# The sample's rows in the mixer and the output projection of a streaming encoder step: other places, other banks, other order

### What is the reference?

```python
h = rms_norm(x, g_pre[l])
p = jnp.matmul(h, w_in[l]).astype(f32)
...                                     # ya: RG-LRU, yb: RWKV-7, yc: SSD, yd: HGRN2
y = jnp.matmul(jnp.concatenate([ya, yb, yc, yd], axis=-1).astype(x.dtype), w_out[l])
x = x + rms_norm(y, g_post[l])
hx = rms_norm(x, g_pre_x[l])
x = x + rms_norm(cross_attn(hx, mk[l], mv[l], mem_w_q[l], mem_w_o[l]), g_post_x[l])
```

### Which lines change?

1. Output pass: the sample's tile at the end is gone. Before the first prompt tile, TensorE multiplies the sample's gated outputs, which stay in SBUF in `gate_io0`, with the unsplit float32 w_out: 32 matmuls in four column tiles of 32, then `fold` adds the four partial sums after tile 0. VectorE's split of w_out writes where the raw weights lie and waits for these reads. The sample's norms run between the prompt tiles 1 and 2.
2. Mixer: the prompt's states are turned inside the sample's tile, the sample's right after its last state; each set is stored as it is ready. The last operations of the sample's tile work on its 32 columns alone.
3. Mixer: the nt scores go to banks 3 and 4 instead of 0 and 1, and the next tile's first inverse level no longer waits for their copy.
4. Mixer: the gate products y_hgrn and y_rwkv of a tile are made in the next tile, after bonus_v; the first two tiles on VectorE are outside its loop.

```diff
@@ mixer_pass: SyncE
+                sync.dma_start(gate_io[j][:, 0:4, TS:2 * TS], yt[1][0:4, :, :].rearrange("t p m -> p t m")).then_inc(lru_in, 16)
...
-            sync.wait_ge(*v_s.at("y_rwkv"))
-            sync.dma_start(yt[1][4:YT, :, :].rearrange("t p m -> p t m"), gate_io[PROMPT % NB][:, :, 0:TS]).then_inc(stored, 16)
-            sync.wait_ge(turned_out, 4)
...
+            for k, (s, state, turned) in enumerate(zip(states_out, states, turns)):
+                sync.wait_ge(turned_out, 2 * k + 2)
+                for src, dst in state_views(s, state[2], turned):
+                    n_out += 1
+                    sync.dma_start(dst, src).then_inc(states_stored, 16)
@@ mixer_pass: TensorE
-                scores(0, khat[j], j).then_inc(*pe_f.did("nt"))
+                scores(3, khat[j], j).then_inc(*pe_f.did("nt"))
...
                         if m == 2:
                             pe.wait_ge(*v_f.at(f"qi2_{k}_{rows[-1].start}", 1))
+                            if k:
+                                pe.wait_ge(*a_s.before())
...
                 pe.wait_ge(*g_f.at(f"u0{rows[-1].start}", 1))
-                pe.wait_ge(*v_f.at("nt_qt", 1))
-                pe.wait_ge(*a_s.before())
                 settle()
                 tu_level(2)
+                pe.wait_ge(*v_f.at("nt_qt", 1))
+                settle()
...
+                else:
+                    pe.wait_ge(*v_s.at("att"))
+                    pe.wait_ge(*a_s.at(f"hk_key{rows[-1].start}"))
+                    settle()
+                    turn_states(lambda k: (prompt[0][NCH % 2], prompt[1])[k][:, :, :], 3)
                 q_level(16)
...
+                else:
+                    pe.wait_ge(*v_s.at(f"wkv{NCH - 1}"))
+                    settle()
+                    turn_states(lambda k: (wkv[NCH % 2], state[1])[k][:, :, :], 5)
                 pe.wait_ge(*a_s.at("yd_copy"))
...
-            at_tile(TILES)
-            for s in back_steps:
-                pe.wait_ge(*s.before())
-                settle()
-            for n, (wkv, ssd_h, _) in enumerate(states):
-                turn_states(lambda k: (wkv[NCH % 2], ssd_h)[k][:, :, :], 2 * n)
@@ mixer_pass: VectorE
+            def finish(j, w):
+                bstt_l(gate_io[j][:, 8:12, w], yd[:, :, w], 0.5, gate_io[j][:, 8:12, w], MUL, MUL, "y_hgrn")
+                bstt_l(gate_io[j][:, 0:4, w], yb[:, :, w], 0.5, gate_io[j][:, 0:4, w], MUL, MUL, "y_rwkv")
...
                 btt(bv[:, :, :], four(0), rv[j], MUL, "bonus_v")
+                if earlier:
+                    v_l.iteration(i - 1)
+                    finish(1 - j, valid(True))
                 qi_level(8)
...
-                btt(yb[:, :, :], yb[:, :, :], bv[:, :, :], ADD, "yb_bonus")
-                bstt(gate_io[j][:, 8:12, :], yd[:, :, :], 0.5, gate_io[j][:, 8:12, :], MUL, MUL, "y_hgrn")
-                bown()
-                bstt(gate_io[j][:, 0:4, :], yb[:, :, :], 0.5, gate_io[j][:, 0:4, :], MUL, MUL, "y_rwkv")
+                btt(yb[:, :, w], yb[:, :, w], bv[:, :, w], ADD, "yb_bonus")
@@ out_pass: VectorE
             for k in range(YT):
                 vec.wait_ge(w_high_made, k + 1)
+                vec.wait_ge(raw_read, k // 4 + 1)
                 vec.tensor_tensor(w_low[:, k, :], w_raw[:, k, :], w_high[:, k, :].bitcast(F32), ALU.subtract).then_inc(w_low_made, 1)
...
-            tail(TILES, LAST, TILES // 2, TS)
@@ out_pass: TensorE
+            def sample_sums():
+                for g in range(YT // 4):
+                    for half in range(2):
+                        for q in range(4):
+                            k = 4 * g + q
+                            y = y_s[:, k, TS:2 * TS] if k < 4 else y_s[:, k - 4, 0:TS]
+                            last = pe.matmul(ps[q * TS:(q + 1) * TS, 4 + half, :], y, w_raw[:, k, half * BANK:(half + 1) * BANK],
+                                             start=g == 0, stop=g == YT // 4 - 1)
+                    last.then_inc(raw_read, 1)
+
+            sample_sums()
             mix(0, 0, True)
+            pe.wait_ge(fold_made, 1)
+            pe.wait_ge(part_made, 1)
+            for half in range(2):
+                last = pe.matmul(ps[0:TS, 6 + half, :], fold[:, :], part[:, half * BANK:(half + 1) * BANK], start=True, stop=True)
+            last.then_inc(folded, 1)
             mix(1, 1)
...
-            mix(TILES, LAST, False, TS)
```

More of the change, by code:

```diff
@@ L1223 @@
             'sa0_0', 'wkv_sum0', 'wkv0', 'h_smid1', 'h_decay1', 'h_states', 'rhs1_0', 'sa1_0', 'wkv_sum1',
-            'wkv1', 'yb_centred', 'yb_normed', 'yd_normed', 'yb_bonus', 'y_hgrn', 'y_rwkv',
+            'wkv1', 'yb_centred', 'yb_normed', 'yd_normed', 'yb_bonus',
+        ],
+        'vector_last': [
+            'y_hgrn', 'y_rwkv',
         ],
@@ L1402, in state_views, with mixer_pass @@
     return out
-def mixer_pass(nc, tag, T, TS, TT, L, pc, h_ends, r_ends, dts, yt, constants, states_out, ahead, ahead_in, top):
+def mixer_pass(nc, tag, T, TS, TT, L, pc, h_ends, r_ends, dts, yt, constants, states_out, ahead, ahead_in, top, gate_io0):
     NCH, NSUB = TT // L, L // SUB
@@ L1437, in mixer_pass @@
         ps = ctx.enter_context(nc.psum_tensor(f"{tag}_ps", [P, 8, BANK], F32))
+        gate_io = [gate_io0] + [sb(f"gate_io{j}", [P, 12, TT]) for j in range(1, NB)]
         xbc = [sb(f"xbc{j}", [P, 6, TT]) for j in range(NB)]
@@ L1442, in mixer_pass @@
         bneg, khat, rk, rv = ([x[:, 4 * n:4 * n + 4, :] for x in rw_in] for n in range(4))
-        gate_io = [sb(f"gate_io{j}", [P, 12, TT]) for j in range(NB)]
         hg_in = [sb(f"hg_in{j}", [P, 20, TT]) for j in range(NB)]
@@ L1500, in mixer_pass @@
         states_stored = sem("states_stored")
+        lru_in = sem("lru_in")
         padded = sem("padded")
@@ L1511, in mixer_pass @@
         back_steps = (pe_s, v_s, a_s, g_s)
+        v_l = Steps(sem("vector_last_steps"), "vector_last", table)
         pe_f = Steps(sem("pe_front_steps"), "pe_front", table)
@@ L1522, in mixer_pass, with valid @@
         assert PROMPT % NB == 0 and TS <= L // 2
+        def valid(more):
+            return slice(0, TT if more else TS)
         block = ctx.enter_context(nc.Block())
@@ L1607, in store @@
             def store(i, j):
-                sync.wait_ge(*v_s.at("y_rwkv"))
+                v_l.iteration(i)
+                sync.wait_ge(*v_l.at("y_rwkv"))
                 sync.wait_ge(*v_f.before())
@@ L1644, in _ @@
             store(i, i % NB)
-            at_tile(PROMPT)
-            sync.wait_ge(*v_s.at("y_rwkv"))
-            sync.dma_start(yt[1][4:YT, :, :].rearrange("t p m -> p t m"), gate_io[PROMPT % NB][:, :, 0:TS]).then_inc(stored, 16)
-            sync.wait_ge(turned_out, 4)
[L1649 to L1655, removed]
+            n_out = 0
+            for k, (s, state, turned) in enumerate(zip(states_out, states, turns)):
[3 more added lines that the diff above has]
+                    sync.dma_start(dst, src).then_inc(states_stored, 16)
+            sync.wait_ge(states_stored, 16 * n_out)
+            sync.wait_ge(stored, 16 * PROMPT)
+            sync.wait_ge(lru_in, 16)
             sync.wait_ge(ahead_in, 16 * len(ahead))
@@ L1720, in body @@
                 pool.wait_ge(*a_s.at("yd_copy"))
-                mul(g_s, yd[:, :, :], yd[:, :, :], bc(gains[:, 1, :], 2, TT), "yd_gain")
+                w = valid(more)
+                mul(g_s, yd[:, :, w], yd[:, :, w], bc(gains[:, 1, :], 2, w.stop), "yd_gain")
                 if more:
@@ L1811, in body @@
                     front_square()
+                w = valid(more)
                 act.wait_ge(*pe_s.at("h_out"))
-                b(yd2[:, :, :], tile_of(7), ACT.Square, "yd_square")
-                b(yd[:, :, :], tile_of(7), ACT.Copy, "yd_copy")
+                b(yd2[:, :, w], tile_of(7)[:, :, w], ACT.Square, "yd_square")
+                b(yd[:, :, w], tile_of(7)[:, :, w], ACT.Copy, "yd_copy")
                 if more:
@@ L2253, in front_inter, with front_yc @@
                 tt(yc2[:, :, :], four(4), e_acs[:, :, :], MUL, "yc_inter")
-            def front_yc(j, n):
+            def front_yc(j, n, w):
                 own()
@@ L2311, in head_nt @@
                 vec.wait_ge(*pe_f.at("nt"))
-                masked(0, nt_qt, "nt_qt")
+                masked(3, nt_qt, "nt_qt")
             def front():
@@ L2319, in front @@
                 front_inter()
-                front_yc(0, 0)
+                front_yc(0, 0, valid(True))
                 front_ssd_state(prompt)
@@ L2324, in front, with states_turned, body @@
                 head_nt()
-                front_norm(0)
-            def body(j, n, more, state, coming):
+                front_norm(0, valid(True))
+            _, _, bstt_l, _, _, _ = makers(v_l)
+            def finish(j, w):
+                bstt_l(gate_io[j][:, 8:12, w], yd[:, :, w], 0.5, gate_io[j][:, 8:12, w], MUL, MUL, "y_hgrn")
+                bstt_l(gate_io[j][:, 0:4, w], yb[:, :, w], 0.5, gate_io[j][:, 0:4, w], MUL, MUL, "y_rwkv")
+            def states_turned(n, bank):
```

(168 more changed lines are left out.)

39 lines of the change are left out of this document (20 added, 19 removed).

### Where does the old version spend its time?

One profiled execution on the slowest core, in us unless ns is written; L12 is line 12 of the kernel. 1 busy time (PEld: TensorE's weight loads), 2 busy tenths in 40 slices (PEclk: granted clock), 3 DMA queues, 4 the chain that ended last, 5 costly groups with the idle time before them and its releaser, 6 DMA issues. The chain is left out here.

```text
span 3368.7 us, 72837 instructions
## 1 busy us (share of the span) xinstructions
PE 3072.3 (91%) x31040; PEld 2688.0 (80%) x31040; DVE 1643.4 (49%) x2523; ACT 932.5 (28%) x1778; POOL 320.2 (10%) x326
## 2 busy tenths in 40 slices
PE   5999999999999998968888888888868999789998
PEld 5999899999999998447777777777756888568876
DVE  7576554566334443225565556555544233244443
ACT  3476534352122121002223222223222111221111
POOL 5000000000000001002131222213110000000000
PEclk9999999999999999989999999999999999899999
DMA  4011222232445223532323232323233333342221
GB/s 118 27 51 40 96 89 79 89 121 67 75 53 99 96 99 140 191 136 78 98 80 97 71 105 72 101 74 97 58 111 114 117 125 125 120 147 74 83 102 44
DMA packets 397644, 316.43 MB, mean 94 GB/s; under 512 B 91104, under 2 KB 365792, under 8 KB 396352
## 3 DMA queue, kind: packets, MB, share of 16 engines
q1 hardware_dynamic: 375088, 303.64, 30.9%
q0 software_dynamic: 2304, 8.39, 0.6%
q10 hardware_dynamic: 19984, 0.35, 0.3%
HBM read 191.97 MB, written 120.35 MB: 93 GB/s over the span
## 5 line engine op out<-in xcount | busy, mean ns | idle before, releaser
L1116 PE MATMUL in_ps<-in_hT_high,in_w_high 128*128 128x420 f32 x2080 | 752.9, 362 | 6.8 <-POOL in_hT_low L501 6.8
L1116 PE MATMUL in_ps<-in_hT_high,in_w_low 128*128 128x420 f32 x2080 | 736.3, 354 | 0.0
L1116 PE MATMUL in_ps<-in_hT_low,in_w_high 128*128 128x420 f32 x2080 | 736.1, 354 | 0.0
L1116 PEld LDWEIGHTS in_ps<-in_hT_high,in_w_high 128*128 128x128 f32 x2080 | 393.0, 189 | 32.3 <-issue 21.6
L1116 PEld LDWEIGHTS in_ps<-in_hT_low,in_w_high 128*128 128x128 f32 x2080 | 392.5, 189 | 13.1 <-issue 6.4
L1116 PEld LDWEIGHTS in_ps<-in_hT_high,in_w_low 128*128 128x128 f32 x2080 | 392.6, 189 | 7.4
L2783 PE MATMUL mixo_ps<-mixo_w_high,mixo_y_high 128*128 128x512 f32 (+1 forms) x544 | 170.3, 394 | 20.4 <-DVE mixo_w_low L2756 20.4
L2783 PE MATMUL mixo_ps<-mixo_w_low,mixo_y_high 128*128 128x512 f32 (+1 forms) x544 | 171.6, 396 | 0.0
L2783 PE MATMUL mixo_ps<-mixo_w_high,mixo_y_low 128*128 128x512 f32 (+1 forms) x544 | 170.4, 394 | 0.0
L1744 ACT ACTIVATE mixp_tu_inv<-mixp_ps 128x512 f32<-128x512 f32 (+1 forms) x170 | 94.4, 555 | 236.3 <-PE mixp_ps L1845 234.9
L2185 DVE TENSOR_TENSOR mixp_qi<-mixp_ps,mixc_eye 128x256 f32<-128x256 f32 x170 | 69.5, 421 | 184.2 <-PE mixp_ps L1845 181.8
(11 more groups left out here) (470 smaller groups left out, 5766.7 us busy)
## 6 DMA issues: line engine op xcount, KB each, us to landing
pc<-in_outs SPq DMA_DIRECT2D x270, 208.0 KB, 2.0
in_w_tile<-in_w_in_dram SPq DMA_DIRECT2D x52, 512.0 KB, 4.0
mixp_rw_in<-pc SPq DMA_DIRECT2D x16, 1024.0 KB, 5.4
mixo_y_in<-yt SPq DMA_DIRECT2D x16, 1024.0 KB, 6.2
mixp_gate_io<-pc SPq DMA_DIRECT2D x48, 256.0 KB, 2.8
mixp_hg_in<-pc SPq DMA_DIRECT2D x16, 768.0 KB, 4.6
yt<-mixp_gate_io SPq DMA_DIRECT2D x16, 768.0 KB, 4.4
pc<-in_full SPq DMA_DIRECT2D x8, 1040.0 KB, 6.2
```

What stands on the lines that cost most here:

```text
L1116: last = pe.matmul(o, left(a, k), right(b, k), start=p is passes[0], stop=p is passes[-1])
```

### How fast was the old version?

| what | value |
|---|---|
| median of 3 executions | 3361.99 us |
| lowest, highest | 3357.03, 3370.91 us |
| the profiled execution: its own time, span | 3370.41 us, 3368.7 us |
| mean granted TensorE clock | 0.972 |
| busy PE (TensorE matmul) | 3072.3 us, 91% |
| busy DVE (VectorE) | 1643.4 us, 49% |
| busy ACT (ScalarE) | 932.5 us, 28% |
| busy POOL (GpSimd) | 320.2 us, 10% |

### What was predicted before the run?

It took TensorE to bound the passes, and a chain through other engines three seams: mixer tiles, mixer's end, output projection's end. 21 + 15 + 20 - 1 = 55 us, 53 taken, gave 3309 us, range 3294 to 3328.

### What happened to the run time?

The kernel now needs 1.7% less time.

The changed kernel takes 3305.36 us (median; 3301.46 to 3309.62), the kernel before 3363.1 us (3357.03 to 3370.91): a ratio of 0.9827, 95% interval 0.9803 to 0.9851, or 57.7 us less. The profiled execution took 3306.56 us with a span of 3304.8 us and a mean granted clock of 0.975; PE was busy for 3050.5 us, DVE for 1653.0, ACT for 930.0, POOL for 325.4.

The account below looks back on a forecast made before the run.

Parts of the forecast that it names:

- the seams of the mixer's tiles: Between mixer tiles, TensorE starts 1.52 us late awaiting the nt copy; 1.37 us won at each of 16, about 21 us.
- the mixer's end: From last gate store to next pass's first load, 13.6 us of turning and storing states move into the sample's tile; net about 15 us.
- the end of the output pass: Of 24.5 us for the sample's product, tail and store, about 4 remain for the prompt's own store: 20 us won.
- the sample's work put elsewhere: In the output projection, the sample's products run while TensorE waits for the weights' split; the fold costs about 1 us.
- The reason given for 1.37 us: At mixer seams VectorE becomes the limit soon after the copy wait goes, so only its loss of 1.37 us counts.
- The 3.8 us for the sample's products: Output projection: 32 products in column tiles cost 3.8 us in the same shape elsewhere, perhaps twice that at the low clock.
- a way to a loss: w_out's split waits for the sample's reads; late products delay stores and loads 4 us a tile: 3372 us; slower 0.01.

### Why was the prediction right?

The prediction was a sum of four places: 21 us at the seams of the mixer's tiles, 15 at the mixer's end, 20 at the end of the output pass, less 1 for the sample's work put elsewhere; 55 us by the sum, 53 taken, 3309 us in all, against 57.7 us won and 3305.4 us measured. The main cause of the gain is that work for which the rest of the core waited, at the ends of two passes and at the seams between tiles, was moved to where others work anyway. The largest part is the sample's product, tail and store at the end of the output pass: put back alone, they cost 22.2 us. Put back alone, turning the states after the sample's tile cost 12.1 us, the nt scores in their old banks 12.6, and the gate products in their own tile 10.3. These four sum to 57.2 us; but each is uncertain by about 10 us (12 for the gate products, from the intervals of the two ratios), taken between the ratios in place of the medians they sum to 70, and the narrow operations of the sample's tile were not undone. So the near agreement with 57.7 is luck.

- The end of the output pass: right. Of the 24.5 us from the issue of the last prompt store to the next pass's first load the prediction left 4; 4.04 us remained, and with the sample put back alone it was 24.56 us again.
- The mixer's end: right in kind, 18.0 us in place of 15. Turning and storing the states between the last gate product and the next pass fell from 13.6 to 1.6 us, the tail before it from 10.7 to 6.7 with operations of a quarter of the width, and the sample's tile lost 2.0 us although the prompt's states are turned in it. With only the turning put back after the sample's tile, 8.5 of the 18.0 us were lost in the trace; how the other 9.5 divide was not tried.
- The seams: right in kind, wrong spread. The prediction took 1.37 us, what VectorE loses, at each of 16 seams (21.9 us, put down as 21). TensorE waited for the nt copy at 10 of them, 17.1 us in all, and in the changed kernel at none. In the traces a tile whose seam lies inside the loop's body got 3.1 us shorter (56.6 to 53.6, medians at the full clock), one that begins with a turn of the loop about 0.6 (57.52 to 56.96). At a turn TensorE stands still for about 3 us in both kernels, and the wait for the nt copy was hidden in that; it cost nothing there. The row from which the prediction worked showed a seam past the loop, and was taken for all. Altogether the seams won 28.0 us in one pair of traces in place of 21, with a scatter of about 4 us between traces of the same mixer. That the estimate came so near is partly luck: seams that won more than 1.37 us made up for turns that won less.
- The reason given for 1.37 us, that VectorE limits as soon as the copy no longer does, is shown inside the loop's body and past the loop. With the products put back alone, TensorE waits 1.51 us for VectorE in place of 0.31; with the scores put back alone it waits 1.67 us for the copy. Of the 3.1 us, these two waits account for 1.45 (1.76 before, 0.31 after). A gap of about 1.0 us later in such tiles, among the products of the HGRN input, which waits for nothing that the profile shows, is also gone. The prediction had no term for it. It stood in six of the seven tiles of the kernel before (0.95 to 1.24 us), and no gap of that size stood at that place with the products put back alone or with the scores put back alone; why is open.
- The cost of the sample's work: mis-sized, -3.1 us in place of -1. The fold took 1.90 us on TensorE, where 1 was estimated, though a fold of the same shape stood at 1.9 us in the trace of the kernel before; the second tile's products began 2.1 us later after the first's. The first tile's began 0.9 us later after the pass's first load (12.2 in place of 11.3 us), because VectorE got its data 7.4 us after that load's issue in place of 6.5; why the load took longer is open. The 3.8 us for the sample's products came from a row that counts 32; but a float32 matmul stands in these rows as two records (the fold's two matmuls as x4), so that row was for 16 matmuls. The 32 of the sample took 8.5 us. That cost nothing, since TensorE waited 3.68 us more for the split of the weights after it.
- The prediction named a way to a loss: the split of w_out waiting for the sample's reads, and the late products delaying stores and loads by 4 us a tile. It did not come about. TensorE's reads of the raw weights ended at 2489.2 us, before VectorE began the split at 2491.5, and the split took 18.25 us in both kernels. The later stores delayed no tile: TensorE's waits for loads in the stretch of the seams were 7.0 us before and 7.3 after, one each.

The four column tiles do run at once: the sample's 64 records fill 8.5 us; at the rate of the fold's four records, which go to one column tile in 1.90 us, they would take 30 us (an estimate). The Trainium skill, "TensorEngine Tiling (Array Packing)", section Key Properties, says that different tiles can load weights and multiply in parallel; this trace agrees.

The moved products met GpSimd. GpSimd adds the bonus bias at the same time, and the second product takes 1.52 us, against 0.67 for the one before it:

```profile
2441.52 1.35 POOL L1678 TENSOR_TENSOR mixp_bv<-mixp_bv,mixc_kvec 128x512 f32<-128x512 f32 x1 [2.76 <-DVE mixp_bv L2203]
```

GpSimd's addition is longer too, 1.42 us at the median, where each of the 17 in the kernel before took 1.04. The Trainium skill, "SBUF — State Buffer", section Who interferes with whom, says that a VectorE instruction with two SBUF inputs contends with a GpSimd instruction that reads SBUF. This trace agrees, the product ending 0.55 us after GpSimd's addition. VectorE stood idle before its next operation even so, 3.32 us there and 0.87 us in a tile inside the body, so no cost of it shows.

### What carries over to other kernels?

Look at the ends of passes for one engine that works while the others wait, and at each seam for the engine that limits next: a wait taken away is worth only the distance to the next one, and the second limit has to move along. In a loop, read a seam inside the body and one at its turn before multiplying, since a standstill at the turn can hide a wait, as it hid the nt copy here. Take a row's count as records: here one float32 matmul made two.

### What did the runs show of the hardware?

- At the seams where the loop turns, every second one in it, TensorE stood still for 2.8 to 3.9 us before the next tile's first matmul (six turns in each of six traces; 3.2 to 3.5 us in the kernel before). The trace calls it "issue" or names a GpSimd operation, and the operand that GpSimd makes for that matmul was ready before (in the changed kernel at 1640.5 us, the matmul at 1645.24). At the first seam past the loop the same place of the kernel before showed 1.52 us, the wait for the copy. That the turn itself takes the time is inferred from the places; no run isolated it.
- Two tiles of the kernel before with a mean granted clock of 0.94 took 59.6 us each, where two of their like at the full clock took 57.5 and 58.3, so that one tile's time means little without its granted clock.
